# Context and late constants loaded earlier, and context's norm and shift spread over the steps of the last down projection

## What was changed

The context is loaded once the fourth gate-up granule of the last layer is done (before: the last, the 44th), the late constants once the twelfth is. ScalarE takes the context's sum of squares at step 3 (before 5) and scales its tile 0 at step 6 (before 11); VectorE takes the mean at 4 (before 6), scales tile 1 at 6 (before 11) and takes the modulation's last third at 12 (before 13). Shift, high part and low part of the transposed context go two of four pieces at a step, at steps 14 and 15, 15 and 16, 16 and 17 (before: all four pieces at 15, 15 and 16). The program of TensorE is unchanged.

```diff
@@ -756,18 +756,18 @@
                                                       ALU.mult, ALU.subtract)
                 last.then_inc(dve.sem, dve.mark(f"{name}_L{j}"))
 
-        def shifted_full_dve(e, name, gain, shift, full, banks=TP):
-
-            for j in range(DK // 2):
+        def shifted_full_dve(e, name, gain, shift, full, banks=TP, js=range(DK // 2)):
+
+            for j in js:
                 e.wait_ge(pe.sem, pe.value(f"{name}_T{j}"))
                 for k in range(2 * j, 2 * j + 2):
                     last = e.tensor_scalar(full[:, k, :], PS[:, banks[j], (k % 2) * SEQ:(k % 2 + 1) * SEQ],
                                            gain[:, k:k + 1], shift[:, k:k + 1], ALU.mult, ALU.add)
                 last.then_inc(dve.sem, dve.mark(f"{name}_F{j}"))
 
-        def shifted_low_dve(e, name, full, dst):
-
-            for j in range(DK // 2):
+        def shifted_low_dve(e, name, full, dst, js=range(DK // 2)):
+
+            for j in js:
                 ks = slice(2 * j, 2 * j + 2)
                 e.wait_ge(act.sem, act.value(f"{name}_H{j}"))
                 e.tensor_tensor(dst[1][:, ks, :], full[:, ks, :], dst[0][:, ks, :].bitcast(F32),
@@ -2460,8 +2460,9 @@
             if layer + 1 < DEPTH:
                 boundary_pool(e, "ffn", layer)
             else:
-                e.wait_ge(granules_done, w_gu[DEPTH - 1].last.cut + 1)
+                e.wait_ge(granules_done, w_gu[DEPTH - 1].granules[3].cut + 1)
                 e.dma_start(ctx_raw[:, :, :], a["ctx_2"].rearrange("b (t p) n -> b p t n", p=P)[0]).then_inc(s_ctx, 16)
+                e.wait_ge(granules_done, w_gu[DEPTH - 1].granules[11].cut + 1)
                 e.dma_start(consts[:, late_at:late_at + late_width], a["const_late"]).then_inc(s_late, 16)
                 e.dma_start(sink[:, :], a["o_sink_2"][0].partition_broadcast(P)).then_inc(s_sink, 16)
                 norm_pool(e, "e_ctx")
@@ -2555,15 +2556,16 @@
                 if n == 2:
                     f_high(GU_CHUNKS - 1)
                 cuts.to(w_down[layer].granules[min(n + 3, FK - 1)])
-                if layer == DEPTH - 1 and n == 5:
+                if layer == DEPTH - 1 and n == 3:
                     e.wait_ge(s_ctx, 16)
                     squares_act(e, "e_ctx", ctx_raw, lambda t: None, e_ctx_normed, root["e_ctx"])
                 elif layer == DEPTH - 1 and n in (7, 10):
                     mod_rows_act(e, 2, (7, 10).index(n))
-                elif layer == DEPTH - 1 and n == 11:
+                elif layer == DEPTH - 1 and n == 6:
                     scale_act(e, "e_ctx", ctx_raw, e_ctx_normed, root["e_ctx"])
-                elif layer == DEPTH - 1 and n == 15:
-                    shifted_act(e, "e_ctx", ctx_full, cT)
+                elif layer == DEPTH - 1 and n in (15, 16):
+                    for j in (0, 1) if n == 15 else (2, 3):
+                        turned_high_act(e, "e_ctx", ctx_full, cT, j)
             if layer + 1 < DEPTH:
                 boundary_act(e, "ffn", layer, cuts, DOWN_BANKS, w_in[layer + 1].granules, in_x_banks(1), 2)
             else:
@@ -2678,17 +2680,18 @@
                 cuts.to(w_down[layer].granules[min(n + 3, FK - 1)])
                 if layer == DEPTH - 1 and n == 3:
                     mod_gain_dve(e)
+                elif layer == DEPTH - 1 and n == 4:
+                    mean_dve(e, "e_ctx", root["e_ctx"])
                 elif layer == DEPTH - 1 and n == 6:
-                    mean_dve(e, "e_ctx", root["e_ctx"])
-                elif layer == DEPTH - 1 and n == 11:
                     scale_dve(e, "e_ctx", ctx_raw, e_ctx_normed, root["e_ctx"])
-                elif layer == DEPTH - 1 and n == 13:
+                elif layer == DEPTH - 1 and n == 12:
                     mod_take_dve(e, 2)
-                elif layer == DEPTH - 1 and n == 15:
-                    e.wait_ge(dve.sem, dve.value("mod_gain"))
-                    shifted_full_dve(e, "e_ctx", *modulated(0, CTX), ctx_full, CTX_T)
-                elif layer == DEPTH - 1 and n == 16:
-                    shifted_low_dve(e, "e_ctx", ctx_full, cT)
+                elif layer == DEPTH - 1 and n in (14, 15):
+                    if n == 14:
+                        e.wait_ge(dve.sem, dve.value("mod_gain"))
+                    shifted_full_dve(e, "e_ctx", *modulated(0, CTX), ctx_full, CTX_T, (0, 1) if n == 14 else (2, 3))
+                elif layer == DEPTH - 1 and n in (16, 17):
+                    shifted_low_dve(e, "e_ctx", ctx_full, cT, (0, 1) if n == 16 else (2, 3))
             if layer + 1 < DEPTH:
                 boundary_dve(e, "ffn", layer, cuts, DOWN_BANKS, w_in[layer + 1].granules, in_x_banks(1))
             else:
```

## What the kernel has to compute

```python
def hybrid_layer(x, ...):
    ...
    h = rms_norm(x, g_ffn_pre)
    gate, up = jnp.split(jnp.matmul(h, w_gate_up), [FFN_HIDDEN], axis=-1)   # FFN_HIDDEN = 2816
    f = jnp.matmul(jax.nn.silu(gate) * up, w_down)
    return x + rms_norm(f, g_ffn_post)

def second_block(x, c, ctx, c_ctx, w_mod, b_mod, norm_g, ...):
    ...
    for l in range(DEPTH):
        mod_l = silu_c @ w_mod[l] + b_mod[l]
        mod_c = silu_cc @ w_mod[l] + b_mod[l]
        sh_l, sc_l, g_l = jnp.split(mod_l, 3, axis=-1)
        sh_c, sc_c, g_c = jnp.split(mod_c, 3, axis=-1)
        h_l = rmsnorm(x, norm_g[l]) * (1 + sc_l[:, None]) + sh_l[:, None]
        h_c = rmsnorm(ctx, norm_g[l]) * (1 + sc_c) + sh_c
        ...
```

## Baseline

| what | value |
|---|---|
| time, median of 3 | 1169.14 us |
| its runs | 1170.88, 1165.14, 1169.14 us |
| profiled execution, own time | 1173.55 us |
| its span | 1171.7 us |
| TensorE (PE) busy | 1093.7 us (93%) |
| VectorE (DVE) busy | 714.6 us (61%) |
| ScalarE (ACT) busy | 566.4 us (48%) |
| TensorE in the chain that ended last | 80% of the span |
| loads of context (1024 KB) and late constants (1344 KB) | issued at 660.96 and 661.78 us, 6.3 and 9.8 us to landing |
| mean DMA rate over the span | 145 GB/s |
| sum of squares of the context, ScalarE L699 | 684.85 to 686.93 us |
| scaling of the context, ScalarE L715 / VectorE L719 | 1.14 us / 0.75 us |
| modulation rows taken, ScalarE L969 | at 688.82 us |
| TensorE clock granted, 690 to 700 us | 0.88 |
| TensorE clock granted, 712 to 725 us | 1.00 |

### One profiled run, no edit

One profiled execution on the slowest core, in us unless ns is written; L12 is line 12 of the kernel. 1 busy time (PEld: TensorE's weight loads), 2 busy tenths in 40 slices (PEclk: granted clock), 3 DMA queues, 4 the chain that ended last, 5 costly groups with the idle time before them and its releaser, 6 DMA issues.

```text
span 1171.7 us, 15623 instructions
## 1 busy us (share of the span) xinstructions
PE 1093.7 (93%) x5973; PEld 903.5 (77%) x5973; DVE 714.6 (61%) x1177; ACT 566.4 (48%) x1037; POOL 132.7 (11%) x126
## 2 busy tenths in 40 slices
PE   4998799999999998799999988999998999999997
PEld 4998577888887998477888856789987578789786
DVE  4858766666645858666666625533345763777564
ACT  4544455555435544356555533433324662434682
POOL 1406001000001406001000000000100002021040
PEclk9999899999999989899999999999999999999999
DMA  8554459555665654449555774323302012334000
GB/s 309 146 157 125 144 164 320 180 180 181 192 184 185 234 157 126 144 144 321 181 181 181 244 259 153 90 78 96 116 27 90 2 37 72 126 108 144 2 2 36
DMA packets 109555, 170.45 MB, mean 145 GB/s; under 512 B 7197, under 2 KB 72746, under 8 KB 109226
## 3 DMA queue, kind: packets, MB, share of 16 engines
q1 hardware_dynamic: 107898, 161.98, 43.5%
q0 software_dynamic: 1440, 6.10, 1.5%
q10 hardware_dynamic: 144, 1.38, 0.3%
HBM read 168.39 MB, written 1.05 MB: 145 GB/s over the span
## 4 chain that ended last, share of the span: by engine, by line
PE 80%; DVE 11%; ACT 5%; issue 3%; DMA 1%; SPq 0%; DVEq 0%; POOLq 0%; POOL 0%; ACTq 0%
PE PS L461 17%; PE PS L462 16%; PE PS L463 16%; DVE low L437 4%; PE PS L2847 3%; PE PS L2849 3%; PE PS L2848 3%; PE PS L951 2%; PE PS L1698 1%; DVE low L434 1%; PE PS L1805 1%; PE PS L1381 1%; ACT high L424 1%; PE PS L1686 1%; PE PS L1643 1%
## 5 line engine op out<-in xcount | busy, mean ns | idle before, releaser
L461 PE MATMUL PS<-high,hT_high 128*128 128x512 f32 (+3 forms) x860 | 333.5, 388 | 16.8 <-DVE low L437 6.6
L462 PE MATMUL PS<-low,hT_high 128*128 128x512 f32 (+3 forms) x860 | 328.3, 382 | 0.0
L463 PE MATMUL PS<-high,hT_low 128*128 128x512 f32 (+3 forms) x860 | 327.6, 381 | 0.0
L437 DVE SCALAR_TENSOR_TENSOR low<-raw,vec_cols,high 128x512 fp32r<-128x512 f32 (+1 forms) x304 | 232.1, 809 | 105.0 <-ACT high L427 105.0
L434 DVE TENSOR_TENSOR low<-raw,high 128x1024 fp32r<-128x1024 f32 (+2 forms) x118 | 138.9, 1186 | 178.0 <-ACT high L424 177.7
L427 ACT ACTIVATE high<-raw,vec_cols 128x512 fp32r<-128x512 f32 (+1 forms) x304 | 190.1, 675 | 116.8 <-PE PS L463 115.4
L424 ACT ACTIVATE high<-raw 128x1024 fp32r<-128x1024 f32 (+2 forms) x122 | 124.1, 1027 | 182.1 <-PE PS L463 98.2
L461 PEld LDWEIGHTS PS<-high,hT_high 128*128 128x128 f32 x860 | 164.8, 192 | 49.4 <-DVE low L437 14.6
L463 PEld LDWEIGHTS PS<-high,hT_low 128*128 128x128 f32 x860 | 165.0, 192 | 25.8
L462 PEld LDWEIGHTS PS<-low,hT_high 128*128 128x128 f32 x860 | 165.0, 192 | 23.9
L2847 PE MATMUL PS<-high,fT_high 128*128 128x512 f32 x176 | 70.3, 399 | 1.3 <-DVE low L434 1.3
(11 more groups left out here) (356 smaller groups left out, 1545.0 us busy)
## 6 DMA issues: line engine op xcount, KB each, us to landing
raw<-w_gate_up SPq DMA_DIRECT2D x176, 256.0 KB
raw<-w_in SPq DMA_DIRECT2D x64, 400.0 KB
raw<-w_mod SPq DMA_DIRECT2D x48, 512.0 KB
raw<-w_down SPq DMA_DIRECT2D x44, 512.0 KB
raw<-o_w_in SPq DMA_DIRECT2D x20, 512.0 KB
raw<-w_out SPq DMA_DIRECT2D x16, 512.0 KB
raw<-e_w_in SPq DMA_DIRECT2D x12, 512.0 KB
raw<-e_w_out SPq DMA_DIRECT2D x8, 512.0 KB
```

The lines of the kernel that those rows point to most:

```text
L437: last = e.scalar_tensor_tensor(g.low[:, i, :], g.raw[:, i, :], g.gain[:, i:i + 1], g.high[:, i, :].bitcast(F32), ALU.mult, ALU.subtract)
L461: e.matmul(bank, xh[:, k, tokens], g.high[:, i, :], start=first and i == 0, stop=False)
L462: e.matmul(bank, xh[:, k, tokens], g.low[:, i, :], start=False, stop=False)
L463: done = e.matmul(bank, xl[:, k, tokens], g.high[:, i, :], start=False, stop=last and i == len(g.rows) - 1)
```

## A guess before measuring

The prediction took TensorE, 93% busy, to bound the kernel, with only idle gaps in the last down projection to win: 2.5 + 1.3 + 0.6 = 4.4 us, giving 1164.6 us, range 1161 to 1168.

## On the chip

The kernel needs nearly the same time, 0.34% less.

The change made the kernel faster by about 4 us: the ratio of after to before is 0.9966, with a 95% interval of 0.9949 to 0.9982. The medians of 22 runs each, taken side by side, are 1170.18 us before and 1166.61 us after; the forecast was 1164.6 us, with a range of 1161 to 1168 us.

What follows compares the result with a forecast made beforehand.

Steps and rivals of the forecast that it cites:

- The take behind the cut of granule 16: Last down projection, context's turning: the modulation's last third on VectorE, taken one step earlier, removes about 2.5 us of TensorE's wait.
- The four low cuts of the context ahead of the cut of granule 20: Last down projection, VectorE: in pieces of two, a step earlier, they fit between the cuts; 1.3 us go.
- The norm out of ScalarE's row behind granule 8: Gap of 3.92 us at the modulation rows: squares of 2.1 us give way to scaling of 1.1 us; 0.6 us won (0.2 to 1.0).
- The fall of TensorE's clock behind that gap: Modulation rows after the 3.92 us gap: a gap still near 3 us probably keeps the dip; otherwise another 1.5 us go.
- The earlier loads of context and constants: Behind the first gate-up chunk: they meet a queue at 349 GB/s, but TensorE has no gap there; counted as nothing.
- The forecast's worst case: Gate-up: 2.4 MB delay granules beyond the ring's cover, 6.9 us plus a 1.5 us clock dip, ending at about 1173 us.
- The sum: Last down projection: 2.5 + 1.3 + 0.6 = 4.4 us won, 5.9 us with the dip gone; all behind it moves up.

## Review

### Why the prediction was right

In this part a granule is a block of weights of up to 512 KB, its cut the splitting into a high part (ScalarE) and a low part (VectorE), and a step the products of one granule in the last layer's down projection.

The main cause: TensorE had two waits that ended with VectorE in this projection, one for a short take of the modulation and one for the cut of a granule that stood behind work on the context, and the change took both away. With the modulation's take moved one step earlier alone, TensorE's stretch up to the context's turning fell from 10.09 to 7.39 us; with the context's shift and cuts given out in pieces alone, the stretch behind it fell from 29.70 to 28.13 us. With the whole change the stage, that is the time from the modulation rows ahead of step 5 to the first product of the context, takes 61.48 us in place of 66.08 us, 4.60 us less. Timed, the kernel fell from 1170.18 to 1166.61 us, ratio 0.9966 (0.9949 to 0.9982), that is 2.1 to 6.0 us. The timed runs alone do not divide the gain: the take alone gave a ratio of 0.9968, take and pieces together 0.9979, the whole change 0.9966, with intervals that overlap. The division rests on the traces, one execution of each kernel.

Point by point:

- **The take behind the cut of granule 16: forecast 2.5 us, measured 2.7 us.** VectorE had to wait for the cut of granule 16, which waits for step 12; TensorE, done with step 12, waited for the tiny take behind that cut. The idle time in the trace was 2.55 us, and 0.15 us more went with it. One step earlier the take ends 0.13 us before TensorE needs it, so it was done in time as forecast, but barely. The Trainium skill, in "PSUM — Partial Sum Buffer", section "Engine vs sequencer instructions", says that the queues of ScalarE, VectorE and GpSimd are strict first in, first out; the trace agrees, as the take of 0.17 us began at 711.16 us although the columns that it reads were done at 703.13 us.
- **The four low cuts of the context ahead of the cut of granule 20: forecast 1.3 us, measured 1.6 us** (29.70 to 28.08 us with the whole change). Here too more went than the gap shown, 1.31 us; the first product behind it took 0.50 us against 0.39 us of the others. The forecast named the four low cuts (2.49 us) as what stood in front. Ahead of them the context's shift in one portion (3.70 us on VectorE) had also held ScalarE's cut of granule 19, which began 6.52 us behind that of granule 18, against 2.80 us with the change. Both were split together, so which of them was needed is not shown.
- **The norm out of ScalarE's row behind granule 8: forecast 0.6 us, measured 0.47 us in TensorE's gap ahead of step 8** (3.92 to 3.45 us). ScalarE's work from cut 8 to the modulation rows fell from 4.94 to 4.23 us; granule 8 itself was cut 9.12 us after the start of the rows ahead of step 5, 0.24 us later than before, where the six traces with unchanged loads have 8.84 to 9.37 us. With the norm moved alone ScalarE's 4.24 us was the same. Over all traces the gap was 3.25 to 3.67 us in the three with the norm moved and 3.88 to 4.41 us in the five without.
- **The fall of TensorE's clock behind that gap: forecast as likely to stay, and it stayed.** The modulation rows behind the gap took 3.61 us against 3.41 us before and 1.92 us ahead of it; in the window of after from 688 to 691 us the granted clock was 0.56, in that of before from 689 to 692 us 0.51. From these rows to the columns TensorE took 12.04 us against 11.84 us, which costs 0.20 us of the gain.
- **The earlier loads of context and constants were counted as nothing, and nothing is seen of them.** Alone they gave a ratio of 1.0003 (0.9982 to 1.0025), and the stretch they moved into took 138.36 us with and without them. Left out of the change they cost nothing: 61.21 us in the stage, and a ratio of 0.9929 (0.9897 to 0.996); whether this kernel is really faster than the whole change stays open. The Trainium skill, in "DMA: Bandwidth & Descriptors", section "Issuing engines are not separate DMA queues", says that transfers issued by different engines run on the same 16 DMA engines and interleave; the trace is in line with this, as the rate over all 16 rose to 338 GB/s from 540 to 560 us, against 298 GB/s before. It was not felt since TensorE had no gap there. The forecast's worst case, 6.9 us for 2.4 MB at 349 GB/s, did not come.
- **The sum: forecast 4.4 us, in the stage 4.6 us, over the whole kernel 3.6 us by the medians and 4.0 us by the ratio.** The stage's 4.60 us are 2.71 + 1.62 + 0.47 - 0.20 us; that they come so near to 4.4 us is in part luck, as two terms were 0.2 and 0.3 us too low and the other errors run the other way. 1169.14 us less 4.4 us is 1164.7 us, not quite the 1164.6 us of the forecast, which is 2.0 us below the measured median; 1.0 us of this is that the kernel before came out at 1170.18 us in 22 runs and not at 1169.14 us as in the first 3.

In the two profiled executions the 5.28 us that the kernel after is ahead at the context's first product (741.08 and 735.80 us) shrink to 4.0 us at the end. The 5.28 us were 0.68 us from ahead of the stage and the 4.60 us. The 1.28 us are lost later, and at least a part of them goes with the clock. TensorE's timeline of after, behind a wait that both traces have:

```profile
910.73 1.11 PE L1630 MATMUL PS<-consts,z_late 128*128 128x128 f32 x4 [0.50 <-DVE z_late L1745]
911.77 1.98 PE L1643 MATMUL PS<-xn,z_late 128*64 128x128 f32 x16
```

Before, the same two took 0.66 and 1.09 us; the window from 910 to 915 us has a granted clock of 0.66 in after. The change does not touch this part. That the change caused this dip is not shown; traces with other parts of the change scatter there too (from the turning of the tokens to the end 421.25 to 424.28 us over the eight kernels traced).

### What to carry to other kernels

A very short instruction can hold the whole kernel when it stands behind a long wait in its engine's order: look for the smallest releaser in brackets, and ask what its engine waited for in front of it. The largest wait left in this projection, the 3.45 us ahead of step 8, is of the same kind; the forecast named it but counted it as staying, and the change left the short take where it was: TensorE waits there for ScalarE's take of the first modulation rows (0.57 us), which stands behind the cuts of granules 8 to 10, although those rows were done at 676.24 us and ScalarE was idle from 672.98 us until granule 8 landed at 683.44 us. A take ahead of the cut of granule 8 would find ScalarE free; no run here tried it. Extra work between cuts belongs in portions no longer than the slack of one cut, one step apart. Before loads are moved earlier to relieve a late transfer, see what frees its slot: here granule 8 was late because its transfer could be issued only 2.56 us after TensorE began the rows ahead of step 5, behind three granules of modulation weights, and with 2.4 MB of other loads moved away it was cut 9.18 us after that mark, inside the 8.84 to 9.37 us seen with those loads where they were.

### What the runs showed of the hardware

- The same wait can be followed by a slow clock or not. After an idle time of 2.55 us ahead of the context's turning, TensorE kept 2.4 GHz in three traces (1.97 us for the 16 turns; granted clock before, 711 to 714 us, 1.00) and was at about 1.2 GHz in one, the kernel with the norm moved alone (3.43 us, 0.53). The four are different kernels in one execution each, so what made the difference is not shown. The Trainium skill, in "TensorE: Matmul & The Clock Gate", section "Part 1: The HAM clock gate (the "warmup" mystery)", says that the clock is 1.2 or 2.4 GHz by how busy TensorE has lately been, and that the point of the change varies from run to run; these four traces agree. So in one of these four executions the gap cost about 1.5 us (3.43 - 1.97) beyond its idle time. In the four traces in which the gap was closed the turning took 1.91 us.
- Stretches without a dip repeat to 0.01 us: gate-up with steps 0 to 4 took 138.35 or 138.36 us in eight traces of eight kernels, while the time ahead of it differed by 5.5 us (531.17 to 536.64 us). With the context's shift and cuts in pieces alone, the stretch behind the turning fell by 1.57 us where ten timed runs gave a ratio of 0.9977 with an interval up to 1.0. A stretch with a wait for a transfer in it is less sharp: from the rows ahead of step 5 to those ahead of step 8 the five traces with the norm as before have 14.40 to 14.93 us.
